# Hybrid attention and PEER block on eight cores: the opening products of ones left out, the own queries in two parts, the row factors turned earlier

## The diff under test

It leaves out the 13 products of ones with which TensorE opens. It puts the queries' piece behind the third fox tile in `HEAD_ITEMS`, so the queries change places with that tile in bank and buffer. TensorE makes the first half of the queries' products (contraction tiles 0 to 3) where it made all of them, then the fox tile (1, 2), then the second half. The row factors are turned one tile earlier, ahead of (1, 1). VectorE clears `qbd` without waiting for the turned queries.

```diff
-HEAD_ITEMS = [(0, 0), (0, 1), (0, 2), (0, 3), (0, META_ITEM), (1, META_ITEM), (1, 0), (1, 1), (2, 0), (1, 2), (1, 3)]
+HEAD_ITEMS = [(0, 0), (0, 1), (0, 2), (0, 3), (0, META_ITEM), (1, META_ITEM), (1, 0), (1, 1), (1, 2), (2, 0), (1, 3)]
...
             "PE": [
...
-                 ("kv", (1, 0)), ("kv", (1, 1)), ("headT", 3), ("rT", 0), ("headT", 4), ("q", 0), ("kv", (1, 2)), ("headT", 5), ("kv", (1, 3)),
+                 ("kv", (1, 0)), ("rT", 0), ("kv", (1, 1)), ("headT", 3), ("headT", 4), ("q", 0), ("kv", (1, 2)), ("headT", 5), ("q", 1), ("kv", (1, 3)),
...
             "DVE": [
...
-                 ("post", 7), ("post", 8), ("post", 9), ("headT", 8), ("rows", 0), ("post", 10), ...
+                 ("post", 7), ("post", 8), ("post", 9), ("headT", 9), ("rows", 0), ("post", 10), ...
...
             pe.wait_ge(s["ones_ready"], 1)
-            for _ in range(13):
-                mm(PS[:, 7 * W:7 * W + P], ones[:, :], ones[:, :], start=True, stop=True)
...
-            def q(_):
-                pe.wait_ge(s["k_evac"], Q_HEAD - 3)
-                two(bank(Q_HEAD % 4), own, lambda h, k: w_q[h][:, k, :], wait=wait_pair("Q")).then_inc(s["q_done"], 1)
+            def q(part):
+                if part == 0:
+                    pe.wait_ge(s["k_evac"], Q_HEAD - 3)
+                ins = two(bank(Q_HEAD % 4), own, lambda h, k: w_q[h][:, k, :], range(part * KD // 2, (part + 1) * KD // 2), wait_pair("Q"), part == 0, part == 1)
+                if part:
+                    ins.then_inc(s["q_done"], 1)
...
             def headT(n):
                 if n == Q_HEAD:
-                    dve.wait_ge(s["headsT"], n + 1)
                     nc.vector.memset(qbd, 0.0).then_inc(s["qbd_clear"], 1)
```

More of the change, by code:

```diff
@@ L308, in build @@
                  ("split", (1, 3)), ("post", 3), ("post", 4), ("post", 5), ("lam", 0), ("forget", 0), ("post", 6), ("norm", 2), ("lam_sum", 0), ("decay", 0),
-                 ("post", 7), ("post", 8), ("post", 9), ("headT", 8), ("rows", 0), ("post", 10), ("xlow", 0), ("xlow", 1), ("score", 0), ("score", 1), ("score", 2), ("mix", 1), ("score", 3),
+                 ("post", 7), ("post", 8), ("post", 9), ("headT", 9), ("rows", 0), ("post", 10), ("xlow", 0), ("xlow", 1), ("score", 0), ("score", 1), ("score", 2), ("mix", 1), ("score", 3),
                  ("gate_read", 0), ("mix", 3), ("score", 4), ("score", 5), ("mix", 4), ("score", 6), ("mix", 5), ("PTlo", 0),
```

## The computation

```python
def _rmsnorm(x, g):
    y = x * lax.rsqrt(jnp.mean(x * x, axis=-1, keepdims=True) + EPS)
    return y * g

h = _rmsnorm(hstream, norm_mix_g)            # 16 meta tokens + 512 tokens, 1024 wide
proj = h @ w_in
# differential branch: q and k of 4 heads x 2 maps, rmsnorm and rope, v 128 wide
dq = _rope(_rmsnorm(dq, diff_qnorm_g), T)
dk = _rope(_rmsnorm(dk, diff_knorm_g), T)
o = _blocked_attention(dq, dk, dv, chunk_ids, chunk_ids)
od = _rmsnorm(o[:, 0] - lam * o[:, 1], diff_subln_g) * (1.0 - lam_init)
# fox branch: 8 heads, rmsnorm, a forget gate that decays with distance
fq, fk = _rmsnorm(fq, fox_qnorm_g), _rmsnorm(fk, fox_knorm_g)
cum = cumsum(log_sigmoid(f_logit + b_forget))
of = _blocked_attention(fq, fk, fv, frame_ids, frame_ids, log_decay=cum)
merged = g_a * (y_a @ w_branch_diff) + g_b * (y_b @ w_branch_fox)
hstream = hstream + merged @ w_out
# PEER: 8 heads, top 16 of 128 x 128 experts each, one row of u and one of v per expert
h2 = _rmsnorm(hstream, norm_ffn_g)
q = (h2 @ peer_w_q).reshape(BLK, 8, 2, 128)
s = jnp.einsum("nhcd,hckd->nhck", q, subkeys)
# top 16 of each half, top 16 of their 256 sums, then
act = gelu(einsum("nd,ned->ne", h2, take(u, eidx)))
y = einsum("ne,ned->nd", softmax(best) * act, take(v, eidx))
```

## Baseline

| | |
|---|---|
| time, median of 3 runs | 390.97 us (389.37 to 391.22) |
| profiled execution: its time, its span | 389.37 us, 387.6 us on the slowest core |
| spans of the cores | 368.5 to 387.6 us |
| busy, of the span | PE 268.0 us (69%), DVE 234.4 (60%), ACT 108.8 (28%), POOL 79.9 (21%) |
| HBM read | 113.72 MB, 294 GB/s over the span |
| expert rows, queue 0 | 67.11 MB in 9360 packets |

### Its profile

The page is one execution under the profiler, slowest core; times in us unless marked ns, Lnnn a source line. Parts: engine busy times, 40 slices in busy tenths (PEclk is TensorE's granted clock), DMA queues, the critical chain, the costliest instruction groups (busy, mean ns, idle before and its releaser), DMA issues.

```text
span 387.6 us, 6164 instructions; the slowest of 8 cores (368.5 to 387.6 us)
## 1 busy us (share of the span) xinstructions
PE 268.0 (69%) x2422; PEld 156.1 (40%) x2422; DVE 234.4 (60%) x612; ACT 108.8 (28%) x255; POOL 79.9 (21%) x77
## 2 busy tenths in 40 slices
PE   7999999999999999997875263244356333333333
PEld 6787883865769998554442010000011000000000
DVE  1968857855893111126461888988887555554444
ACT  3933645444773112023213310311211000000000
POOL 1001000000000000004361252263187545600000
PEclk9988888888888888888999555555555555555555
DMA  7999699998979963986999999999999999999994
GB/s 191 308 327 300 183 297 337 287 313 275 289 222 290 331 228 68 320 267 185 299 333 339 332 333 333 336 342 335 333 336 339 327 326 327 342 340 328 337 331 139
DMA packets 18737, 114.38 MB, mean 295 GB/s; under 512 B 2581, under 2 KB 3605, under 8 KB 6165
## 3 DMA queue, kind: packets, MB, share of 16 engines
q0 software_dynamic: 9360, 67.11, 52.0%
q1 hardware_dynamic: 9349, 46.88, 39.3%
HBM read 113.72 MB, written 0.26 MB: 294 GB/s over the span
## 4 chain that ended last, share of the span: by engine, by line
PE 49%; DMA 24%; DVE 16%; issue 4%; ACT 3%; POOL 2%; SPq 0%; DVEq 0%; POOLq 0%
DMA ring<-uv,idx 22%; PE PS L528 13%; DVE dot_junk L1480 7%; PE PS L662 4%; PE PS L453 3%; PE PS L454 3%; PE PS L455 3%; PE PS L660 2%; PE PS L592 2%; PE PS L519 2%; POOL ring L1533 2%; DMA xw<-x_w 2%; PE PS L510 2%; PE PS L467 1%; PE PS L696 1%
## 5 line engine op out<-in xcount | busy, mean ns | idle before, releaser
L845 PE MATMUL PS<-ring,diag 128*32 128x256 f32 x512 | 68.7, 630 | 107.2 <-DVE diag L1467 107.2
L1480 DVE CUSTOM_DVE_ANT_0 dot_junk<-ring,h2dup 128x1024 f32<-128x1024 f32 x64 | 78.2, 1222 | 33.1 <-DMA ring<-uv,idx 33.0
L1533 POOL DMA_INDIRECT ring<-uv,idx x63 | 74.1, 1176 | 85.7 <-PE PS L845 53.6
L845 PEld LDWEIGHTS PS<-ring,diag 128*32 128x32 f32 x512 | 12.9, 140 | 162.7 <-DVE diag L1467 159.0
L1099 ACT ACTIVATE act<-dots 128x1 f32<-128x1 f32 x64 | 13.1, 204 | 146.4 <-DVE dots L1480 146.4
L1467 DVE TENSOR_SCALAR diag<-stack,act,gate 128x32 f32<-128x32 f32 x64 | 24.6, 385 | 26.7 <-ACT act L1099 26.5
L1509 POOL TENSOR_TENSOR pair_sums<-top 128x1 f32<-128x1 f32 x1 | 0.2, 188 | 137.8 <-DVE top L1388 137.8
L1320 DVE TENSOR_SCALAR mix_fox<-PS,small 128x256 f32<-128x256 f32 x8 | 3.9, 484 | 27.2 <-PE PS L668 27.2
L528 PE MATMUL PS<-chunk,hTo 128*32 128x256 f32 x192 | 18.2, 438 | 0.0
L453 PE MATMUL PS<-w_hi,h_hi 128*128 128x512 f32 x40 | 17.7, 443 | 0.0
L455 PE MATMUL PS<-chunk_lo,h_hi 128*128 128x512 f32 x40 | 17.3, 433 | 0.0
(11 more groups left out here) (257 smaller groups left out, 532.9 us busy)
## 6 DMA issues: line engine op xcount, KB each, us to landing
chunk<-w_in SPq DMA_DIRECT2D x12, 1024.0 KB, 14.9
pq_chunk<-w_pq SPq DMA_DIRECT2D x8, 1024.0 KB, 15.2
xw<-x_w SPq DMA_DIRECT2D x8, 512.0 KB, 10.4
w_value<-w_in SPq DMA_DIRECT2D x4, 1024.0 KB, 9.4
late_chunk<-w_in SPq DMA_DIRECT2D x2, 1024.0 KB, 19.8
xin<-x SPq DMA_DIRECT2D x4, 512.0 KB, 23.1
w_branch<-w_bf SPq DMA_DIRECT2D x2, 1024.0 KB, 11.2
w_branch<-w_bd SPq DMA_DIRECT2D x2, 1024.0 KB, 8.5
```

The lines of the kernel that those rows point to most:

```text
L845: ins = mm(bank(Y_BANK[t])[q * HOWN:(q + 1) * HOWN, 0:QUARTER], diag[:, j % 4, :], ring[j % RING][:, D + q * QUARTER:D + (q + 1) * QUARTER ...
L1480: nc.vector.tensor_tensor_reduce(out=dot_junk, in0=ring[j % RING][:, 0:D], in1=h2dup[t], scale=1.0, scalar=0.0, op0=ALU.mult, op1=ALU.add, ...
L1533: nc.gpsimd.indirect_dma_start(ring[j % RING], None, uv, bass.IndirectOffsetOnAxis(ap=idx[:, j:j + 1], axis=0)).then_inc(gathered[j % RING ...
```

## On the chip

Run time went down by 4.2%.

The changed kernel takes 375.38 us (median of 12, 373.81 to 376.80) against 390.87 us for the kernel before (median of 14, 389.37 to 393.40), a ratio of 0.9577 with a 95% interval of 0.9536 to 0.9618. It is faster by 15.5 us, and on this chip no execution of either kernel comes near the other's.

The account below looks back on a forecast made before the run. TensorE was taken to set the pace where the change acts, busy from 81.0 to 95.5 us at a granted clock of 0.81. Terms of +0.5, -1.0 and +0.2 us summed to -0.3 us: 390.5 us, range 387.5 to 392.8 us.

Parts of the forecast that it names:

- Removing the ones frees nothing by itself: At TensorE's start: the ones take 5.36 us, but the first key products wait for operands ready about 6.31 us anyway.
- the term for the clock: Early dense work on TensorE: the granted clock of 1.00, seen until 14.4 us, could last up to 5 us longer; -1.0 us.
- The first nine products at 1.2 GHz: First key products: without ones they may take 4.6 us for 2.3, overrunning the wait for the second contraction tile; +0.5 us.
- The strongest way to the other side: TensorE's start: the second and third contraction tiles also stay at 1.2 GHz, ending near 393.5 us; slower by over 0.5%: 0.22.
- The queries in two parts and the earlier row factors: Queries to first scores: later turning can hold scores 0 to 0.6 us, the row factors' saved wait is off path; +0.2 us.
- The path: From keys and queries to the end: TensorE's time passes to the first expert rows, and the end waits for those rows.

## Afterwards

### Why the prediction was wrong

**The main cause.** In the kernel before, a pair of cores that share a die (0 and 1 in its profile) fell to a granted clock of 0.81 at 14.4 us and stayed there until 172 us, in which TensorE works without a pause and sets the pace. Those two took 387.0 and 387.6 us and the other six 368.5 to 372.7 us, and the slowest core is the time. The 13 opening products of ones, with the idle time behind them, bring the fall about. In the profile of the changed kernel all cores stay at 1.00 to beyond 151 us and take 370.1 to 373.2 us. With nothing but the ones taken from the kernel before, 7 of 10 executions were under 377 us and the median was 372.61 us, where on the same chip the kernel before had 6 of 31 and 388.18 us. With the ones put back into the changed kernel it was 4 of 12 and 388.78 us, on that chip too. The change does not make an undisturbed execution (one under 377 us, where no pair of cores fell) shorter: on the second chip the six of the kernel before took 370.19 to 374.67 us, and the ratio of the undisturbed ones was 1.0020 (0.9977 to 1.0063) with the ones left out. What it buys is that executions are rarely disturbed.

**"Removing the ones frees nothing by itself".** On the timeline that was nearly true, as the first key products of core 1 start at 5.81 us where they started at 6.31, and TensorE still waits for the second contraction tile. But it priced the ones as work only. What they cost was clock: 17 us on two cores. The first load of expert rows moved from 175.2 us on core 1 to 158.6 us, and the end with it.

**The step that failed: the term for the clock, -1.0 us.** The prediction let the clock of 1.00 last 5 us longer, because the work began 5 us later, and gained 1 us. The way was right and the mechanism and the size were not: the clock did not fall later, it did not fall in all of the 157 us, which was worth 17 us on cores 0 and 1 and 15.5 us of the time. The error was to take 0.81 for what this kernel's dense products always get. In the profile before, the spans of the cores ran from 368.5 to 387.6 us on equal work, with two cores at a mean clock of 0.69 and six at 0.75 to 0.76, and those six had the same products at 1.00. An estimate from those spans alone, with cores 0 and 1 brought down to the slowest of the other six (372.7 us), gives 14.9 us, close to what was measured. The Trainium skill (TensorE: Matmul & The Clock Gate, Part 1) describes a limiter that takes a die to 13/16 of the clock, which is the level of 0.81 seen here, and holds it while the load lasts; the trace agrees with the level and the holding. The page has the whole die fall under dense work of three of its cores. The trace differs: here cores 2 and 3 stayed at 1.00 beside cores 0 and 1 at 0.81, and in the changed kernel all eight work densely at 1.00. The measurement decides.

**The first nine products at 1.2 GHz, put at +0.5 us.** Right: they took 4.2 us in place of 2.3 on core 1, and the wait behind them hid most of it. The Trainium skill (TensorE: Matmul & The Clock Gate, Part 1) has the array start at half its clock, and the trace agrees. The price can be read against a kernel that keeps the ones and fills the idle time, over the executions under 377 us alone: medians of 371.40 against 371.77 us on the second chip, and of 374.51 against 375.46 us on the third, so 0.4 to 1.0 us, within the spread of the executions.

**The strongest way to the other side** was a slow start, with the second and the third contraction tile at half pace too, at 393.5 us. Cores 4 and 7 had the first half of that: the second tile ran at half pace, to about 15 us, and the third at full pace. The first expert load of core 7 came at 160.2 us against 157.0 before. That is 3 us on one core, and it costs nothing beside 17 us.

**The queries in two parts and the earlier row factors, put at +0.2 us.** A term near zero, as the runs have it: with the ones in place the new order gave medians of 388.78 against 388.18 us, and a ratio of 1.0021 (0.9957 to 1.0085) over the executions under 377 us. The turned queries stood in `qbd` 0.9 us before the scores began on core 7. The second half of the queries' products ended at 69.6 us on core 1, where the forecast had 74.5 us, since TensorE was at 1.00 and not at 0.81. Whether the order keeps some executions from being disturbed that the ones left out alone do not save is open: 17 of 18 under 377 us for the change, over two chips, against 10 of 16 for the ones left out, but 5 of 6 against 3 of 6 on the one chip where both ran.

**The path.** Right: time won ahead of the first expert rows arrives at the end whole, as 211.5 to 213.0 us pass from the first load to the end on cores 1 and 7, before and after.

**What the ones need to do harm.** With the ones kept and ten more filling the idle time before the second contraction tile, the clock stayed up in 7 of 9 executions (kernel before: 6 of 31 on that chip), and in 6 of 6 in the new order (kernel before: 0 of 11 there). So full pace, a pause, and full pace again is the pattern that precedes the fall. The likely reading, argued and not shown, is that leaving the ones out breaks it by running the first products at half pace, and filling breaks it by having no pause of more than 0.83 us in the traces taken. That the filling works through the pause and not through something else it moves was not tried separately.

The pattern is not enough alone on one core: core 7 of the kernel before had it to within 0.05 us as cores 0 and 1 did, and kept 1.00.

```profile
10.24 0.93 PE L467 MATMUL PS<-w_hi,h_hi 128*128 128x512 f32 x3 [1.64 <-ACT h_hi L873]
```

The two traces that hold a fall have something in common, though. The pair that fell (0 and 1 in the kernel before, with pauses of 1.64 and 1.63 us; 4 and 5 with the ones put back, with 1.38 and 1.80 us) is the only pair of which both cores came through a pause of more than a microsecond still at 1.00. The partner of core 7, core 6, went to 0.50. Two traces are few, and this was not tried, so why a pair falls, and which, stays open. So does what makes the disturbed executions of 382 to 386 us. They are the only disturbed ones left with the ones out alone (6 of 16), and their fallen cores take 379 to 382 us on the second chip where those of the kernel before mostly take 384 to 387. If it is the same clock held to the same end, the fall comes some 35 us later, an estimate from 17 us lost over 157 us and 13 us lost here.

### What to carry to other kernels

Read spans and granted clock of every core before pricing anything: where cores with equal work differ by several per cent at different clocks, the largest term of a change may be which clock the slowest gets. Products that only keep TensorE busy are not free; judge them by the clock of all cores over the whole dense stage, and if they are kept, fill the pause between them and the dense work. Here the cores that fell had pauses of 1.4 to 1.8 us, and the filled kernels had at most 0.83 us in their traces. Compare many executions and give counts, as one profile can show either level.

### What the runs showed of the hardware

In both traces that hold a fall the level of 0.81 comes to two cores at once, 0 and 1 in one kernel and 4 and 5 in another, at 14 to 15 us, and leaves the other two of the die at 1.00. The list of spans and mean clocks of every execution is wider: in all 57 disturbed ones of the 113 so listed, the cores with a low mean clock (under 0.73) are whole pairs, 0 and 1, 2 and 3, 4 and 5 or 6 and 7. In 29 of them it is one pair, and in others both pairs of a die, as with the ones put back, where cores 4 to 7 took 384.9 to 387.3 us in one execution. So the pair is the unit, and the reach runs from one pair to, once, all eight cores. The level is held for as long as the dense products last, 157 us in the kernel before.

In the same profile of the kernel before, cores 2 to 6 did something else: after 1.9 to 3.4 us of idle time their granted clock went to 0.50, for some 3 us on four of them and nearly 7 us on core 6, and came back to 1.00. This is core 2 on the timeline, and in a window of time:

```profile
11.66 1.62 PE L467 MATMUL PS<-w_hi,h_hi 128*128 128x512 f32 x3 [2.95 <-ACT h_hi L873]
```

```profile
12.00:13.00 1.00, 1.00 (x3) 0.79 (x3) 0.71 (x2) 1.00 (x3) 0.00 (x0) 0.50 1.04 307
```

They lost 1.5 to 3 us each by it, an estimate from half of that time, and ended at 369.5 to 372.7 us; of the three cores that kept 1.00 across the pause, two later fell to 0.81. And the granted clock reads 1.00 while the first products of the changed kernel run at half pace (1.62 us for three, where 0.93 is full pace), so at the start the pace has to be read from the durations, not from that column.
